# A two-layer block on one core: VectorE makes the first sixteen low weight parts and the S5 output powers

## The chip, the core and the metric

One core of a Trainium2 chip runs the whole program; the times are device microseconds of one execution, and the profile is of one execution. TensorE is PE, VectorE is DVE, ScalarE is ACT, GpSimd is POOL, and SP issues most DMAs.

## What is computed

A block of 1024 tokens and 1024 channels: a norm, a wide projection into retention and an S5 state space, cross attention over 256 memory tokens, and a second layer with four mixers and a feed-forward. The change touches the prologue and the part around the S5 tables:

```
h    = rms_norm(x, norm1_g)                      # 8 tiles of 128 tokens: x0..x7
m    = rms_norm(mem, norm_mem_g)                 # 2 tiles: m0, m1
ka   = m @ xa_wk;   va = m @ xa_wv               # "xk", "xv"
u    = h @ w_in[:, 3072:4096];  qk, v, ... = h @ w_in[...]
abar = exp(dt*(a_re + i*a_im));  f = (abar-1)/a  # S5 parameters
tables: abar^j * f*b  (input powers XPW), abar^(i+1) * c  (output powers CPW), j,i = 0..7
x    = scan over chunks of 8 tokens with these tables; y = tables applied to u and to the states
```

## The kernel before

Every product of the projections is made of three: each fp32 operand is split into a high part (rounded to fp32r) and a low part (the difference), and hi*hi + hi*lo + lo*hi are summed. A gemm is a list of units of 24 matmuls. In order: xk (8 units of 256 columns, weight blocks 0 and 1), xv (4 units of 512, blocks 2 and 3), u (16 units, blocks 4 and 5), qk (16 units, blocks 6 and 7), v, gret, gs5. I call them xk0..xk7, xv0..xv3, u0..u15, qk0...

**Weights.** A block of 512 columns comes in two halves of 1 MB, r = 2b and 2b+1 (`halves`). SP loads half r into RAW[r%2] as soon as the low part of half r-2 is made (semaphore `w_split`). POOL makes the high part W_HI (`pool_split`, L420); for the first half of block b it first waits until block b-2 has been multiplied (`mm_done`), because W_HI and W_LO have two slots. POOL also makes the low part W_LO (L426), except for the halves in DVE_HALVES = (0, 1, 2, 3, 4, 6, 8), which DVE makes (`dve_split_first`, L406). PE waits for both low parts of a block before its first unit.

**Norm tiles.** ACT squares a tile and takes the root, DVE scales it into XN, PE turns it (8 transposes, `pe_turn`), ACT copies the high part out of PSUM (`act_hi`, L649), DVE subtracts for the low part (`dve_lo`, L622). x6 and x7 go where the operand of m0 and m1 lies, so they are evicted after xv3.

**S5 tables.** DVE computes 32x128 parameters in small chained steps (here blocks A, B and C), PE turns them, DVE makes the input powers in four slices of eight rounds (four instructions a round; rounds are chained), and POOL the output powers CPW likewise (`pool_s5_tables`). PE turns the input powers (`bt0`..`bt15`, four to a slice, shown as pairs of 8 transposes at L1042) and makes one matmul group R per slice (L1051, L1055); SP stores CPW to cc_d after each slice, and the next slice of output powers waits for that store. After the last slice SP stores the Toeplitz rows (toep_d), loads eight small columns, and only then loads u back for the scan (`sp_s5_in`, U8): DVE regroups it (URq), PE turns it ("turn 0", L1108) between qk4 and qk5.

**Order.** Each engine runs in order. The order is made when the program is built: `together` merges generators by the number each yields, `paced(stage, start, step)` scales these numbers. Numbers are ranks, not waits: an instruction that waits holds up all behind it on its engine.

Of the kernel before, what the change touches and what calls it, by code (L numbers as in the profile page):

```python
# [132 lines left out]
def build(nc, I, out):  # L133
# [263 lines left out]
    DVE_HALVES = (0, 1, 2, 3, 4, 6, 8)  # L397
    BOTH_HALVES = 10

    def dve_split_first(dve, times):  # L400
        for r, time in zip(DVE_HALVES, times):
            b, half, width = halves[r][3], halves[r][4], halves[r][6]
            ks = slice(4 * half, 4 * half + 4)
            yield time
            dve.wait_ge(*w_hi(r + 1))
            nc.vector.tensor_tensor(W_LO[:, b % 2, ks, 0:width], RAW[:, r % 2, :, 0:width],  # L406
                                    W_HI[:, b % 2, ks, 0:width].bitcast(F32), ALU.subtract)\
                .then_inc(*w_split.by(1))
# [136 lines left out]
    def act_norm_tiles(act, q, start, ready, turned_too=True, free={}):  # L545

        for i in range(TT + 3):
            if i < TT:
                yield start + i + 1.1
                act.wait_ge(*ready(i))  # L550
                act_square(act, q, i)
            if 1 <= i <= TT:
                yield start + i + 1.2
                act_norm_root(act, q, i - 1)
            if turned_too and i >= 3:
                yield start + i + 1.3
# [20 lines left out]
    def dve_norm_tiles(dve, q, chain, start):  # L577

        for i in range(1, TT + 3):
# [12 lines left out]
            if i >= 3:  # L592
                yield start + i + 1.3
                dve_lo(dve, q, i - 3)
# [116 lines left out]
    T34 = at("T34", "x", 28672, [P, 2, 2, SLP, SP_])  # L711
# [28 lines left out]
    XK_START, XK_UNIT, XV_START, XV_UNIT = 18.0, 2.95, 42.0, 5.5  # L740
# [7 lines left out]
    def bt_time(n):  # L748

        return 3.6 + 3.7 * (n // 4) + (0.0, 0.05, 1.0, 1.05)[n % 4]  # L750

    def sp_first(sp):
        sp.dma_start(X[:, MEM_TILE:TT, :], rows_of(I["mem"][0])).then_inc(*x_in.by(16))
        for dst, src in (
                (w(0), I["s5_a_re"][0].rearrange("(q b) s -> q (b s)", b=2)),
                (w(1), I["s5_a_im"][0].rearrange("(q b) s -> q (b s)", b=2)),
                (PWA[:, 2, 0:2], I["s5_log_dt"].rearrange("a (q b) -> (a q) b", b=2))):
            sp.dma_start(dst, src).then_inc(*s5_in.by(16))
# [28 lines left out]
    def sp_s5_tables(sp):  # L787
        outs = [(bt_time(n) + 0.8, n, None) for n in range(2 * SLP)]
        outs += [(time, None, i) for i, time in enumerate((3.0, 9.0, 14.8, 18.8))]
        for time, n, i in sorted(outs, key=lambda x: x[0]):  # L790
# [5 lines left out]
            sp.wait_ge(*s5_cpw(4 * SC * (i + 1)))  # L796
# [36 lines left out]
    def dve_s5_params(dve, chain):  # L833
# [7 lines left out]
        V.memset(halfpi[:, :], math.pi / 2).then_inc(*s5_small.by(1))  # L841
        dve.wait_ge(*s5_in(S5_PARAMS))
# [7 lines left out]
        yield 18  # L850
# [16 lines left out]
        yield 28  # L867
# [20 lines left out]
        yield 53  # L888
        dve.wait_ge(*xn_full(turned_base(1) + TT))
        V.memset(ZER[:, :], 0.0).then_inc(*s5_rsb.by(1))  # L890

    def dve_s5_tables(dve, chain):
# [10 lines left out]
        yield 58.5  # L903
        dve.wait_ge(*s5_prm(1))
        dve.wait_ge(*s5_in(S5_LOADED))
        for i in range(NSL):
# [5 lines left out]
            yield 58.6 if i == 0 else 72.0 + i  # L912
# [7 lines left out]
            for e in range(SC):  # L920
                yield 60.0 + 2.4 * e if i == 0 else 72.0 + i
# [7 lines left out]
            if i >= 1:  # L929
                read_back(i - 1)  # L930
        read_back(NSL - 1)

    def pool_s5_tables(pool, i):

        G = nc.gpsimd
        if i:
            pool.wait_ge(*s5_out(32 * i))
        else:
            pool.wait_ge(*s5_prm(1))
            pool.wait_ge(*s5_cp(8))  # L940
            pool.wait_ge(*xn_turned(turned_base(1) + TT))
        shape, pairs = [P, 2, SLP, SP_], slice_pairs(i)

        def spread(k):
            return PRM[:, k, pairs].unsqueeze(1).unsqueeze(3).to_broadcast(shape)

        src = CP[:, :, pairs, :]
        for n in range(SC):
            made = 4 * (SC * i + n)
            G.tensor_tensor(T34[:, 0], src, spread(0), ALU.mult).then_inc(*s5_cpw.by(1))  # L950
            G.tensor_tensor(T34[:, 1], src, spread(6), ALU.mult).then_inc(*s5_cpw.by(1))
            pool.wait_ge(*s5_cpw(made + 2))
            G.tensor_tensor(CPW[:, 0, :, n, :], T34[:, 0, 0], T34[:, 1, 1], ALU.subtract).then_inc(*s5_cpw.by(1))
            G.tensor_tensor(CPW[:, 1, :, n, :], T34[:, 0, 1], T34[:, 1, 0], ALU.add).then_inc(*s5_cpw.by(1))
            pool.wait_ge(*s5_cpw(made + 4))
            src = CPW[:, :, :, n, :]

    def act_first(act):

        yield 5  # L960
# [10 lines left out]
    def act_s5_params(act):  # L971
        yield 4
        act.wait_ge(*s5_in(S5_PARAMS))
        act.activation(PWA[:, 3, 0:2], PWA[:, 2, 0:2], ACT.Exp).then_inc(*s5_act.by(1))
        yield 12.5
# [4 lines left out]
        yield 54.5  # L980
# [8 lines left out]

    def act_s5_tables(act):  # L990
# [8 lines left out]
    def pe_first(pe):  # L999
# [6 lines left out]
        for t in range(TT - 2):  # L1006
            yield 28 + 3.6 * t
            pe_turn(pe, 1, t)
        yield 48
        pe.wait_ge(*s5_small(4))  # L1010
        pe.wait_ge(*op_lo_done(turned_base(1) + TT - 3))
# [10 lines left out]
        yield 54.1  # L1022
        pe.wait_ge(*s5_prm(1))
        pe_turn(pe, 1, TT - 2)
        yield 60
        pe.wait_ge(*s5_cp(8))
        pe_turn(pe, 1, TT - 1)

    def pe_s5_tables(pe):
        T = nc.tensor  # L1030
        for n in range(2 * SLP):
            i, XPW = n // 4, XPW2[n // 4 % 2]
            yield bt_time(n)
            if n == 0:
                pe.wait_ge(*op_lo_done(turned_base(1) + TT))
# [45 lines left out]
    def sp_s5_in(sp):  # L1081
        yield 3
# [57 lines left out]
    def dve_s5_in(dve):  # L1140
        dve.wait_ge(*s5_cpw(16 * SC))
# [1827 lines left out]
    with nc.Block() as block:  # L2969
        @block.sync  # L2970
        def _(sp):
            sp_first(sp)
            together(paced(sp_weights_steps(sp, 2 * gemms["gret"].first_block + 4, gemms["u"].first_block), 4, 1),
# [47 lines left out]
        def _(pool):  # L3021
            pool_split(pool, 0, 10)
            pool_s5_tables(pool, 0)
            pool_split(pool, 10, 12)
            pool_s5_tables(pool, 1)
            pool_split(pool, 12, 14)
            pool_s5_tables(pool, 2)
            pool_s5_tables(pool, 3)
            pool_split(pool, 14, len(halves))
# [115 lines left out]
```

## Time and profile before

| | us |
|---|---|
| median of 3 runs (lowest, highest) | 2821.3 (2816.11, 2836.09) |
| the profiled execution, its time | 2821.98 |
| its span, first to last instruction | 2820.2 |
| PE busy in the span | 2589.4 (92%) |
| DVE busy | 1160.4 (41%) |
| ACT busy | 573.0 (20%) |
| POOL busy | 701.1 (25%) |
| granted PE clock, share of full | 0.952 |

Busy shares are over the whole span; a change in one stage is read from that stage's windows, its chain of waits, and the engines' timelines.

### The profile page before, as it was taken

Reading aid. Unit: us, or ns where it says so; the run is one execution under the profiler, and the core shown is the slowest. Engines: PE = TensorE matmul, PEld = TensorE weight load, DVE = VectorE, ACT = ScalarE, POOL = GpSimd, SP = SyncE. Lnnn points to the kernel's source line nnn. Section 1 sums busy time; section 2 is a strip of 40 time slices with the busy share of each in tenths; the row PEclk is TensorE's granted clock in tenths of the full one; section 3 lists DMA queues with packets and bytes.
Section 4 is the critical chain, followed back from the end, with each engine's and each line's share of the span. In section 5 each row is a group of like instructions: output and inputs, shape, how many; then the busy total and the mean of one; then the engine's idle time right before and its main releaser. Section 6 shows DMA issues by size and latency. Waiting matters only on the chain.

```text
span 2820.2 us, 36467 instructions
## 1 busy us (share of the span) xinstructions
PE 2589.4 (92%) x15202; PEld 2131.8 (76%) x15202; DVE 1160.4 (41%) x1950; ACT 573.0 (20%) x901; POOL 701.1 (25%) x323
## 2 busy tenths in 40 slices
PE   5699999999898999989989698877989999999998
PEld 5588888877676778887877686655768888888887
DVE  7690258752677534041612233554142222222223
ACT  4111112113211002140423223444020000000002
POOL 2584323230022124111212110001122222333230
PEclk9899999999998999999999898888989999999999
DMA  7445442234345451522323341013211111111101
GB/s 246 129 158 174 139 146 80 107 100 154 104 157 184 159 196 63 194 79 82 116 91 102 101 148 57 32 47 109 68 45 45 45 45 45 45 46 58 59 22 60
DMA packets 225844, 284.64 MB, mean 101 GB/s; under 512 B 30801, under 2 KB 143410, under 8 KB 225714
## 3 DMA queue, kind: packets, MB, share of 16 engines
q1 hardware_dynamic: 193458, 234.41, 25.8%
q10 hardware_dynamic: 32256, 48.35, 4.6%
q8 instruction: 100, 1.64, 0.2%
q14 instruction: 30, 0.25, 0.0%
HBM read 200.83 MB, written 81.89 MB: 100 GB/s over the span
## 4 chain that ended last, share of the span: by engine, by line
PE 78%; DVE 10%; DMA 3%; ACT 3%; issue 2%; POOL 2%; SPq 1%; ACTq 0%; DVEq 0%; POOLq 0%
PE PS L460 22%; PE PS L2861 17%; PE PS L463 14%; PE PS L2878 8%; PE PS L1242 2%; PE PS L1240 1%; POOL W_LO L426 1%; PE PS L1579 1%; PE PS L1778 1%; PE PS L1798 1%; PE PS L637 1%; PE PS L1578 1%; DVE T L923 1%; DMA LAS<-st_d 1%; DVE T L924 1%
## 5 line engine op out<-in xcount | busy, mean ns | idle before, releaser
L420 POOL TENSOR_SCALAR W_HI<-RAW 128x2048 fp32r<-128x2048 f32 (+1 forms) x66 | 132.1, 2002 | 1450.7 <-PE PS L460 566.6
L460 PE MATMUL PS<-W_HI,OP_HI 128*128 128x512 f32 (+1 forms) x1184 | 309.2, 405 | 19.7 <-issue 9.2
L460 PE MATMUL PS<-W_LO,OP_HI 128*128 128x512 f32 (+1 forms) x1184 | 288.7, 386 | 0.0
L460 PE MATMUL PS<-W_HI,OP_LO 128*128 128x512 f32 (+1 forms) x1184 | 286.4, 384 | 0.0
L426 POOL TENSOR_TENSOR W_LO<-RAW,W_HI 128x2048 fp32r<-128x2048 f32 (+1 forms) x59 | 272.7, 4622 | 43.3 <-DVE W_LO L406 38.6
L460 PEld LDWEIGHTS PS<-W_HI,OP_HI 128*128 128x128 f32 x1184 | 223.6, 197 | 67.5 <-issue 15.5
L460 PEld LDWEIGHTS PS<-W_LO,OP_HI 128*128 128x128 f32 x1184 | 221.9, 190 | 45.3
L460 PEld LDWEIGHTS PS<-W_HI,OP_LO 128*128 128x128 f32 x1184 | 219.0, 188 | 43.7
L463 PE MATMUL PS<-OP_HI,W_HI 128*128 128x512 f32 (+1 forms) x768 | 196.1, 400 | 11.2 <-DVE W_LO L406 6.8
L484 ACT ACTIVATE OST<-PS 128x512 f32<-128x512 f32 (+2 forms) x164 | 94.5, 577 | 540.8 <-PE PS L463 272.0
L2934 DVE TENSOR_TENSOR AB<-PS,GSB 128x512 f32<-128x512 f32 x44 | 30.4, 691 | 390.7 <-ACT GSB L2917 390.7
L2861 PE MATMUL PS<-OP_HI,W_HI 128*128 128x512 f32 x704 | 176.0, 392 | 14.0 <-POOL W_LO L2843 14.0
L463 PE MATMUL PS<-OP_HI,W_LO 128*128 128x512 f32 (+1 forms) x768 | 185.9, 385 | 0.0
L463 PE MATMUL PS<-OP_LO,W_HI 128*128 128x512 f32 (+1 forms) x768 | 183.8, 382 | 0.0
L2861 PE MATMUL PS<-OP_HI,W_LO 128*128 128x512 f32 x704 | 174.7, 390 | 0.0
L463 PEld LDWEIGHTS PS<-OP_HI,W_HI 128*128 128x128 f32 x768 | 143.5, 197 | 40.2 <-DVE W_LO L406 7.2
L2861 PE MATMUL PS<-OP_LO,W_HI 128*128 128x512 f32 x704 | 173.9, 389 | 0.0
L463 PEld LDWEIGHTS PS<-OP_HI,W_LO 128*128 128x128 f32 x768 | 143.5, 193 | 28.7
L2861 PEld LDWEIGHTS PS<-OP_HI,W_HI 128*128 128x128 f32 x704 | 132.9, 189 | 41.8 <-POOL W_LO L2843 14.3
L463 PEld LDWEIGHTS PS<-OP_LO,W_HI 128*128 128x128 f32 x768 | 141.4, 190 | 27.5
L2841 POOL TENSOR_SCALAR W_HI<-RAW 128x2048 fp32r<-128x2048 f32 x22 | 43.3, 1967 | 459.3 <-PE PS L2861 374.8
L2943 DVE TENSOR_TENSOR X<-X,PS 128x512 f32<-128x512 f32 x176 | 119.6, 686 | 91.3 <-PE PS L2878 91.3
(427 smaller groups left out, 3670.7 us busy)
## 6 DMA issues: line engine op xcount, KB each, us to landing
RAW<-in_w_in SPq DMA_DIRECT2D x28, 1024.0 KB, 5.3
RAW<-in_w_gate_up SPq DMA_DIRECT2D x44, 512.0 KB, 4.7
RAW<-in_w_out SPq DMA_DIRECT2D x12, 1024.0 KB, 7.7
RAWD<-in_w_down SPq DMA_DIRECT2D x11, 1024.0 KB, 4.9
x_d<-X SPq DMA_DIRECT2D x2, 4096.0 KB, 16.4
X<-x_d SPq DMA_DIRECT2D x2, 4096.0 KB, 14.0
ptok_d<-OST ACTq DMA_DIRECT2D x24, 256.0 KB, 2.0
pch_d<-OST ACTq DMA_DIRECT2D x24, 256.0 KB, 2.0
```

Source lines behind the costliest of these rows:

```text
L420: nc.gpsimd.tensor_scalar(hi, raw, 1.0, 1.0, ALU.mult, ALU.mult).then_inc(*w_hi.by(1))
L426: nc.gpsimd.tensor_tensor(W_LO[:, b % 2, 4 * half:4 * half + 4, 0:width], raw, hi.bitcast(F32), ALU.subtract).then_inc(*w_split.by(1))
L460: ins = nc.tensor.matmul(PS[:, bank, 0:width], act_part[:, k, (g.tile0 + a) * P:(g.tile0 + a + 1) * P], w_part[:, slot, k, 0:width], start ...
L463: ins = nc.tensor.matmul(PS[:, bank, 0:width], w_part[:, slot, k, a * P:(a + 1) * P], act_part[:, k, g.tile0 * P + h * HALF:g.tile0 * P + ...
L484: act.activation(OST[:, s % 4, 0:width], PS[:, unit_bank[g.first + n], 0:width], func)\
L637: ins = nc.tensor.transpose(PS_T(turn_bank(n))[:, c, :], XN[:, t % 2, c * P:(c + 1) * P], ident)
L1242: ins = T.matmul(o, SCAN[lo:lo + 64, c, 4 * q + g // 2, 0:NCH], CY2[b][lo:lo + 64, g // 2, c, :], start=False, stop=c == 1)
L2841: G.tensor_scalar(hi, raw, 1.0, 1.0, ALU.mult, ALU.mult).then_inc(*ff_whi.by(1))
L2861: ins = nc.tensor.matmul(PS[:, bank, :], w[:, 0, k, m * 256 + f * P:m * 256 + (f + 1) * P], x[:, k, th * HALF:(th + 1) * HALF], start=n == ...
L2878: ins = nc.tensor.matmul(PS[:, 4 + v % 4, :], a[:, f, t * P:(t + 1) * P], w[:, f, c * HALF:(c + 1) * HALF], start=n == 0 and f == 0, stop= ...
L2934: V.tensor_tensor(AB[:, u % 2, :], PS[:, 2 * (u % 2) + 1, :], GSB[:, u % 2, :], ALU.mult)\
L2943: V.tensor_tensor(X[:, t, c * HALF:(c + 1) * HALF], X[:, t, c * HALF:(c + 1) * HALF], PS[:, 4 + v % 4, :], ALU.add).then_inc(*ff_x.by(1))
```

## The change

- DVE_HALVES becomes the first sixteen halves; POOL only makes high parts until then. Halves 0 to 9 are placed in the prologue by a list of ranks, 10 to 15 between the S5 tables (`dve_low_part`).
- The output powers move from POOL to DVE (`outputs`), placed after the input powers of the following slice.
- The three parameter loads move from SP's queue to ACT's, ahead of everything there. A Sqrt on a constant is put ahead of the squares of m0 and m1.
- The ranks of the norm tiles are spread (5.2 a tile from 6.4, before 3.6 from 15), x6 and x7 are turned before xv2 and xv3 and evicted after xv3 by a later rank; the parameter turns and the c turns move behind u0; parameter blocks B, C and the two memsets, bt, the stores of cc_d and the weight loads get new ranks.

```diff
-    DVE_HALVES = (0, 1, 2, 3, 4, 6, 8)
-    BOTH_HALVES = 10
+    DVE_HALVES = tuple(range(16))
+    BOTH_HALVES = 17
+    def dve_low_part(dve, r):
+        ...
+        dve.wait_ge(*w_hi(r + 1))
+        nc.vector.tensor_tensor(W_LO[:, b % 2, ks, 0:width], RAW[:, r % 2, :, 0:width],
+                                W_HI[:, b % 2, ks, 0:width].bitcast(F32), ALU.subtract).then_inc(*w_split.by(1))
...
-                yield start + i + 1.3
+                yield start + i + 1.3 + (late if i - 3 in free else 0.0)
...
-    XK_START, XK_UNIT, XV_START, XV_UNIT = 18.0, 2.95, 42.0, 5.5
+    XK_START, XK_UNIT, XV_START, XV_UNIT = 19.0, 3.3, 46.0, 6.3
+    NORM_START, NORM_TILE, NORM_LATE = 6.4, 5.2, 2.4
     def bt_time(n):
-        return 3.6 + 3.7 * (n // 4) + (0.0, 0.05, 1.0, 1.05)[n % 4]
+        return (3.8, 6.8, 11.4, 16.2)[n // 4] + (0.0, 0.05, 1.0, 1.05)[n % 4]
 sp_first: the three loads of s5_a_re, s5_a_im, s5_log_dt go; act_first begins with them
 sp_s5_tables:
-        outs += [(time, None, i) for i, time in enumerate((3.0, 9.0, 14.8, 18.8))]
+        outs += [(time, None, i) for i, time in enumerate((8.6, 13.4, 18.2, 20.4))]
-            sp.wait_ge(*s5_cpw(4 * SC * (i + 1)))
+            sp.wait_ge(*s5_cpw(2 * SC * (i + 1)))
 dve_first:
         for t in range(2):
-            yield 6.8
+            yield 6.8 + t
             dve_norm_var(dve, 0, t)
-        for t in range(2):
-            yield 7.6 + t
             dve_norm_recip(dve, 0, chain, t)
 dve_s5_params: A at 5 (before 1), B at 40 (18), C at 62 (28),
   memset CPB at 51 (45.4), ZER at 64 (53), PRM copies at 80 (51)
 dve_s5_tables:
+        def outputs(i):
+            pairs = slice_pairs(i)
+            if i:
+                dve.wait_ge(*s5_out(32 * i))
+            else:
+                dve.wait_ge(*s5_cp(8))
+                dve.wait_ge(*xn_turned(turned_base(1) + TT))
+            ...
+            for n in range(SC):
+                chain(V.tensor_tensor(T12[:, 0], src, spread(0), MUL))
+                chain(V.tensor_tensor(T12[:, 1], src, spread(6), MUL))
+                V.tensor_tensor(CPW[:, 0, :, n, :], T12[:, 0, 0], T12[:, 1, 1], SUB).then_inc(*s5_cpw.by(1))
+                V.tensor_tensor(CPW[:, 1, :, n, :], T12[:, 0, 1], T12[:, 1, 0], ADD).then_inc(*s5_cpw.by(1))
+                dve.wait_ge(*s5_cpw(2 * (SC * i + n + 1)))
+                src = CPW[:, :, :, n, :]
         for i in range(NSL):
             ...   # input powers of slice i
             if i >= 1:
                 read_back(i - 1)
+                dve_low_part(dve, LOW_FIRST + 2 * i - 1)      # LOW_FIRST = 10
+                outputs(i - 1)
+            if i < NSL - 1:
+                dve_low_part(dve, LOW_FIRST + 2 * i)
         read_back(NSL - 1)
-    def pool_s5_tables(pool, i):
-        ...
+        outputs(NSL - 1)
 act_first:
+        yield 4
+        act.activation(st[:, 63:64], halfpi[:, :], ACT.Sqrt)
 pe_first:
-        for t in range(TT - 2):
-            yield 28 + 3.6 * t
+        for t in range(TT):
+            yield NORM_START + NORM_TILE * (t + 3.2) + 1.5
             pe_turn(pe, 1, t)
 pe_s5_tables: the parameter turns and the c turns now stand at rank 0.4, behind u0
 programs:
-            together(paced(sp_weights_steps(...), 4, 1),
+            together(paced(sp_weights_steps(...), 2.5, 1),
-            pool_split(pool, 0, 10)
-            pool_s5_tables(pool, 0)
-            ...
+            pool_split(pool, 0, len(halves))
-                     dve_split_first(dve, (12.2, 15.2, 22, 25, 34, 46, 58)),
+                     dve_split_first(dve, (9, 9.5, 24, 29.5, 35, 37.3, 47, 49.4, 58, 60.5)),
```

## Rows read from the trace of the kernel before

**Rows 1.** Windows by stage: us, busy time (count) per engine, granted clock, DMA share, GB/s

```profile
0.00:64.36 64.36, 35.53 (x241) 34.76 (x241) 51.52 (x76) 26.43 (x47) 16.69 (x12) 0.95 0.70 251
64.36:116.38 52.02, 30.49 (x146) 24.91 (x144) 29.06 (x25) 13.21 (x22) 16.56 (x7) 0.78 0.56 144
116.38:236.47 120.09, 118.73 (x575) 98.38 (x575) 95.07 (x138) 17.73 (x32) 103.73 (x137) 0.95 0.42 143
```

**Rows 2.** Chain that ended last, 60 to 120 us: start, us, what

```profile
77.63 4.50 POOL W_LO L426
...
97.34 1.03 ACT OP_HI L649
```

**Rows 3.** Groups by line, 0 to 116.38 us: count, busy, mean ns, idle before

```profile
L420 POOL TENSOR_SCALAR W_HI<-RAW 128x2048 fp32r<-128x2048 f32 x10 | 19.3, 1935 | 44.2 <-DMA RAW<-in_xa_wk 26.6 <-DMA RAW<-in_xa_wv 10.8 <-PE PS L463 3.8
...
L406 DVE TENSOR_TENSOR W_LO<-RAW,W_HI 128x2048 fp32r<-128x2048 f32 x7 | 15.8, 2276 | 0.0
...
L622 DVE TENSOR_TENSOR OP_LO<-PS,OP_HI 128x1024 fp32r<-128x1024 f32 x10 | 12.2, 1220 | 25.0 <-ACT OP_HI L649 25.0
...
L484 ACT ACTIVATE OST<-PS 128x256 f32<-128x256 f32 (+1 forms) x12 | 5.4, 450 | 11.7 <-PE PS L463 10.8 <-ACT OST L484 0.9
```

**Rows 4.** Timelines of DVE and ACT at the start: start us, us, instruction

```profile
9.16 1.93 DVE L816 TENSOR_SCALAR PWA<-PWA 32x128 f32<-32x128 f32 x1
...
11.80 1.28 ACT L543 ACT_TABLE_LOAD   x1 [2.84 <-DVE st L564]
13.10 0.30 ACT L543 ACTIVATE st<-st 128x1 f32<-128x1 f32 x2
```

**Rows 5.** PE's timeline: xk0, xk2, xk3 begin; u0, u1 begin

```profile
26.63 2.08 PE L463 MATMUL PS<-OP_HI,W_HI 128*128 128x256 f32 x8 [6.77 <-DVE W_LO L406]
...
34.94 1.12 PE L463 MATMUL PS<-OP_HI,W_HI 128*128 128x256 f32 x8
...
37.82 1.12 PE L463 MATMUL PS<-OP_HI,W_HI 128*128 128x256 f32 x8
...
116.38 3.75 PE L460 MATMUL PS<-W_HI,OP_HI 128*128 128x512 f32 x8 [9.20 <-issue]
...
124.09 1.98 PE L460 MATMUL PS<-W_HI,OP_HI 128*128 128x512 f32 x8
```

**Rows 6.** DVE's timeline: first and last of block B's 15 instructions; a scale

```profile
26.50 0.59 DVE L838 TENSOR_TENSOR PWB<-PWB 32x128 f32<-32x128 f32 x2
...
34.80 0.28 DVE L838 TENSOR_TENSOR PWB<-PWA 32x128 f32<-32x128 f32 x1
...
39.84 1.29 DVE L598 SCALAR_TENSOR_TENSOR XN<-X,st,GROW 128x1024 f32<-128x1024 f32 x1
```

**Rows 7.** DMA issues, 0 to 300 us: KB each, median us to landing

```profile
RAW<-in_xa_wv SPq DMA_DIRECT2D x4, 1024.0 KB, 5.7
```

**Rows 8.** Chain that ended last, 198 to 300 us: bt pair, u unit, unit behind R

```profile
206.00 0.87 PE PS L1042 x8
206.87 5.46 PE PS L460 x24
...
216.64 7.17 PE PS L460 x24
```

**Rows 9.** DVE's timeline: two rounds of input powers begin, POOL idle

```profile
207.20 0.42 DVE L923 TENSOR_TENSOR T<-XPWb,PRM 128x256 f32<-128x256 f32 x1
...
208.65 0.42 DVE L923 TENSOR_TENSOR T<-XPWb,PRM 128x256 f32<-128x256 f32 x1
```

**Rows 10.** Timelines of SP, POOL and PE at the end of the tables

```profile
207.97 1.76 SPq L798 DMA_DIRECT2D cc_d<-CPW  x2
...
216.61 0.62 POOL L950 TENSOR_TENSOR T<-CP,PRM 128x256 f32<-128x256 f32 x1 [11.04 <-DMA cc_d<-CPW]
...
241.45 7.20 SPq L804 DMA_DIRECT2D toep_d<-RSB  x8
...
265.36 0.66 PE L1108 MATMUL PS<-CONST,URq 128*128 128x128 f32 x4 [1.11 <-DVE URq L1150]
```

More of the change, by code:

```diff
@@ L543, in act_norm_root, with act_norm_tiles @@
         act.activation(st[:, o + 16 + t:o + 17 + t], st[:, o + 8 + t:o + 9 + t], ACT.Sqrt).then_inc(*st_b.by(1))
-    def act_norm_tiles(act, q, start, ready, turned_too=True, free={}):
+    def act_norm_tiles(act, q, start, ready, turned_too=True, free={}, late=0.0):
         for i in range(TT + 3):
@@ L575, in dve_scaled_inplace, with dve_norm_tiles @@
                                        ALU.mult, ALU.mult).then_inc(*inplace.by(1))
-    def dve_norm_tiles(dve, q, chain, start):
+    def dve_norm_tiles(dve, q, chain, start, late=0.0):
         for i in range(1, TT + 3):
@@ L592, in dve_norm_tiles @@
             if i >= 3:
-                yield start + i + 1.3
+                yield start + i + 1.3 + (late if i - 3 >= TT - 2 else 0.0)
                 dve_lo(dve, q, i - 3)
@@ L930, in dve_s5_tables @@
                 read_back(i - 1)
+                dve_low_part(dve, LOW_FIRST + 2 * i - 1)
+                outputs(i - 1)
+            if i < NSL - 1:
+                dve_low_part(dve, LOW_FIRST + 2 * i)
         read_back(NSL - 1)
-    def pool_s5_tables(pool, i):
[L935 to L956, printed above, removed]
-    def act_first(act):
+        outputs(NSL - 1)
+    def act_first(act):
+        for dst, src in (
+                (w(0), I["s5_a_re"][0].rearrange("(q b) s -> q (b s)", b=2)),
+                (w(1), I["s5_a_im"][0].rearrange("(q b) s -> q (b s)", b=2)),
+                (PWA[:, 2, 0:2], I["s5_log_dt"].rearrange("a (q b) -> (a q) b", b=2))):
+            act.dma_start(dst, src).then_inc(*s5_in.by(16))
+        yield 4
+        act.activation(st[:, 63:64], halfpi[:, :], ACT.Sqrt)
         yield 5
@@ L3034, in _ @@
             together(act_first(act), act_s5_params(act),
-                     paced(act_norm_tiles(act, 1, 0, lambda t: nx_in[t // 2](16), free={TT - 2: mm_done(gemms["xv"].end)}), 15, 3.6),
+                     paced(act_norm_tiles(act, 1, 0, lambda t: nx_in[t // 2](16), free={t: mm_done(gemms["xv"].end) for t in (TT - 2, TT - 1)}, late=NORM_LATE), NORM_START, NORM_TILE),
                      paced(act_gemm_store_steps(act, "xk", lambda b, a, h, w: ka_d[(4 * b + a) * P:(4 * b + a + 1) * P, :]),
@@ L3065, in _ @@
             together(dve_first(dve, chain), dve_s5_params(dve, chain), dve_s5_tables(dve, chain),
-                     dve_split_first(dve, (12.2, 15.2, 22, 25, 34, 46, 58)),
-                     paced(dve_norm_tiles(dve, 1, chain, 0), 15, 3.6))
+                     dve_split_first(dve, (9, 9.5, 24, 29.5, 35, 37.3, 47, 49.4, 58, 60.5)),
+                     paced(dve_norm_tiles(dve, 1, chain, 0, late=NORM_LATE), NORM_START, NORM_TILE))
             dve_s5_in(dve)
```

85 lines of the change are left out of this document (33 added, 52 removed).

## The prediction

> **What bounds the kernel now.** I read the windows by stage first, then the chain of waits of the prologue, then each engine's timeline with the build order beside it. The windows show where there is anything to win: from u0 on (116.4 us) PE is busy 118.7 of 120.1 us [rows 1], so moving work of other engines can't speed that stretch up, only break it. Before u0 PE is busy 35.5 of 64.4 us up to xv0 and 30.5 of the 52.0 between xv0 and u0 [rows 1]. That second stretch holds four units (21.8 us at 5.46, [rows 8]) and a few turns; the rest is a chain of waits: a POOL low part of 4.5 us ahead of xv2, and behind xv3 the evictions of x6 and x7 one after the other [rows 2]. POOL needs 4.5 us for a low part [rows 2], DVE 2.28 [rows 3].
>
> The profiled execution took 2822.0 us, the median of the runs is 2821.3: I add my differences to the latter. About 1% (28 us) is what a measurement of this kernel can tell from no change.
>
> **Up to xk0.** The Sqrt table load of 1.28 us stood between the variances and the roots of m0, m1 [rows 4]; the early Sqrt takes it off that path: 1.3. The low parts of r0, r1 (2 x 2.28) now stand before the low parts of m0, m1 (2 x 1.22), so that they fill DVE's wait for PE and ACT, and 2.1 less lies behind it [rows 3]. The parameter loads free SP and start early; DVE's block A is still hit by POOL's first conversion, as its step of 1.93 us was [rows 4]; I count nothing for them. xk0 begins at 26.6 - 1.3 - 2.1 = 23.2 [rows 5]. The Trainium skill, "ScalarE: Activation LUTs", What ACT_TABLE_LOAD costs, counts a drain of about 1.38 us with each load, about 2.66 in all. Here the root begins 0.02 us behind the load; by the page the move would be worth 2.7 and all that follows would come 1.4 earlier.
>
> **xk0 to xk4.** xk0 to xk2 took 11.2 us from cold [rows 5], with one turn (0.87, eight transposes as in a bt pair, [rows 8]) they end at 35.3. On ACT the high part of x0 stands behind the store of xk2: done at about 37.1 (1.03 for itself, [rows 2]; 0.45 for the store, [rows 3], and about as much for its issue). On DVE its low part (38.3) stands ahead of the low part of r3. xk3's end (38.2) releases POOL's conversion of r4, which locks DVE out for 1.9, as in [rows 4]. Low r3 ends at 38.4 + 1.9 + 2.3 = 42.6: xk4.
>
> **xk4 to xv0.** Low r3's end frees the buffer for r5: 5.7 to land [rows 7], 1.9 to convert [rows 3], so 50.2; DVE's low r5 waits for it (52.5), and behind it stand variance, reciprocal and scale of x3 (1.5, [rows 6]): 54.0. Turn, xk7 (2.9, [rows 5]): 57.8. This frees a slot, and POOL converts r6 and r7 just when DVE runs block B: 8.6 us before, two of its steps blocked, so 5.3 clean [rows 6]; begun at about 55 and blocked for 3.8 it ends at 64. Scale and turn of x4 stand behind B on DVE and ahead of xv0 on PE: xv0 at 66.5, against 64.4 [rows 1]. So far nothing is won.
>
> **xv0 to u0.** Now the parts are at hand: a cold start (7.7 for a unit instead of 5.46, [rows 5, 8]) 2.3, four units 21.8, three turns 2.6, and 1.3 where x7's scale waits on DVE behind low r8, whose conversion xv1's end releases. 28.0 instead of 52.0: u0 begins at 94.5, 21.9 earlier. The evictions of x6 and x7 are hidden under u0 (two of 1.03 and two of 1.22 behind xv3, under 5.46). Bounds: if no conversion hits DVE on the path and r5 is not late, u0 comes at 87; if each of five more conversions costs 1.9, at 104.
>
> **u0 to u15.** 16 units 87.4, six bt pairs 5.2, three R at 4.3 (from the unit's end, 206.87 + 5.46, to 216.64) 12.9, two groups of parameter turns 1.7, three units behind an R at 7.17 instead of 5.46, 5.1 [rows 8]: 112.3. A round of powers takes DVE 1.45 with POOL idle [rows 9], so a slice 11.6. The first input slice can begin 8.5 behind u0's start and, with two conversions in it, ends at 24; PE comes to bt0 at 23.5. The second half of block 5 (low r11, for u8) is ready some 11 us early, input slice 3 (the third) 10 us early. u15 ends at T = 94.5 + 112.3 + 0.5 = 207.3.
>
> **Behind u15: two new waits.** Low r14 stands on DVE ahead of the last input slice. Half 14 opens block 7, and POOL may convert it only when block 5, u15 included, is multiplied. So DVE, done with its second output slice at about T - 25, idles until T. Then: conversions of r14 and r15 (3.9) and low r14 (2.3) T + 6.2; the slice's diagonal 0.9 and powers 11.6, T + 18.7. PE does qk0 (T + 5.5) and stands at bt12 until T + 18.7: **13.2 us**. Queued behind: all PE work.
>
> Behind it on DVE: read-back and low r15 2.7, third output slice 11.6, T + 33.0. SP stores it to cc_d; before, the next output slice began 8.6 after such an issue [rows 10]: T + 41.6 (R of slice 4, whose read-back also stands there, is done at T + 38). Fourth output slice T + 53.2. Then SP: store 1.8, and from the first toep store to turn 0 it took 23.9 us (241.45 to 265.36, [rows 10]: eight stores, eight columns, the load of u, its landing, the regroup), all of it unchanged: turn 0 at T + 78.9. PE, from T + 18.7: two pairs 1.7, qk1 and qk2 10.9 and a cold start 2.3, R 4.3, qk3 7.2, qk4 5.5: there at T + 50.6. It waits **28 us**. Before, this tail ran on POOL beside DVE's input powers, and PE met it 1.1 late [rows 10].
>
> **Sum.** Turn 0 at 207.3 + 78.9 = 286.2, against 265.4: +20.8; the next unit is cold, +2.3. From there the order is the old one and PE-bound: +23, 2844. Counted by parts: 13.2 + 28.3 + two cold starts of 2.3, less the 21.9 won, 24, the same within 1 us. With u0 at 87 it is 2837, at 104, 2854; the store landing in 5 instead of 8.6 takes 3.6, a queue filled by 1 MB just ahead of the toep stores adds up to 3.
>
> **Rivals.** (1) The forecast, 2831 to 2856: 0.55. (2) Faster side: the last input slice is ready when PE comes to bt12, so that the tail starts early and neither wait arises; then the 22 us stay: 2799, at u0 = 87, 2792. It decides at one point, whether the conversion of r14 can run before u15 ends; for it speaks that bt12 was given a rank close behind qk0, against it the slot rule of `pool_split`, and that DVE takes its list in order. 0.12. (3) The first wait comes, the second is mostly hidden: of SP's 23.9 only 7.2 are the toep issues [rows 10], and 16.7 go to the columns, the load of u and its landing, behind a full queue; were half of that the queue's, and the third store landed in 5, PE would wait some 12 us less: 2832, with u0 at 87 some 2825, and 2820 if the fourth R is early too. 0.13. (4) The prologue wins little: DVE, busy 51.5 of the first 64.4 us [rows 1], gets the low part of r5 there and of r7 and r9 soon behind, and every conversion lands in its steps; u0 at 104 to 116 and the two waits as above: 2854 to 2866. 0.20. That the low parts do not move is excluded by the list; that the parameters "begin at once" may be true and worth nothing, as A is not on the path once r1's conversion is awaited.
>
> **How the numbers follow.** Likeliest is (1), 2844; its own range 2831 to 2856. Over 8 in 10: down into (3) and up into (4), 2815 to 2860. Slower by over 1% (above 2849.5): the 0.20 of (4) and 0.11 of (1), 0.31; faster by over 1% (below 2793): the low end of (2), 0.05; within 1%: 0.64.
>
> **What would show it.** In the new profile: u0 between 87 and 104; a PE gap of about 13 us in front of the first turns (L1042) behind qk0, released by DVE's input powers, with DVE idle ahead of a low part before it; a second gap of about 28 us in front of turn 0, released by the regroup; SP's chain of cc_d, toep_d and columns in the chain that ended last. Wrong I would be if low r14 ran before u15, if the tables' rounds took 2.5 us instead of 1.45, or if DVE became so late that PE also waits at bt0 to bt8.

## The result and the profile after

The changed kernel took 2844.89 us (median of 4 runs, 2842.42 to 2853.09), the kernel before 2822.49 in the same rounds: a ratio of 1.0091, interval 1.0065 to 1.0117. The forecast was 2844, within 1% with the highest chance. The profiled execution took 2842.65, its span is 2840.9.

The windows by stage, columns as in [rows 1]. The first edge is where the old kernel began xv0 (the new one does at 66.76); the others are the new kernel's: u0 at 94.33, the end of u15 at 212.90, turn 0 at 288.18.

```profile
64.36:94.33 29.97, 28.00 (x129) 23.26 (x129) 24.42 (x32) 5.99 (x11) 3.80 (x2) 0.91 0.35 105
94.33:212.90 118.57, 115.83 (x551) 96.05 (x550) 74.92 (x184) 22.21 (x39) 7.62 (x4) 0.93 0.45 149
212.90:288.20 75.30, 34.89 (x171) 28.72 (x169) 40.16 (x104) 5.57 (x10) 3.79 (x2) 0.75 0.47 136
```

The first line is the gain: from xv0's stage to u0 the old kernel needed 52.02 us with PE busy for 30.49 [rows 1], the new one 29.97 with PE busy for 28.00. The third line is the loss: PE works 34.89 of 75.30 us. The old kernel was PE-bound at the end of its tables; this is its window from its last R to just behind turn 0:

```profile
236.47:272.50 36.03, 34.37 (x163) 28.26 (x162) 1.39 (x4) 4.19 (x7) 10.96 (x3) 0.95 0.79 223
```

DVE is busy for only 40.16 of the 75.30 us, so DVE is not full either: PE stands for DVE, and DVE's longest waits there end with a DMA's landing (15.03 us for the toep_d stores, 9.35 for u).

PE's timeline after (start, us, instruction, and in brackets the wait before it and who ended it):

```profile
25.85 2.05 PE L465 MATMUL PS<-OP_HI,W_HI 128*128 128x256 f32 x8 [4.79 <-DVE OP_LO L624]
...
87.91 1.09 PE L639 MATMUL PS<-CONST,XN 128*128 128x128 f32 x8 [1.19 <-DVE XN L600]
...
94.33 1.98 PE L462 MATMUL PS<-W_HI,OP_HI 128*128 128x512 f32 x8
...
144.73 1.62 PE L1039 MATMUL PS<-CONST,XPWb 128*128 128x128 f32 x8 [2.75 <-ACT BTa L1000]
...
231.01 1.97 PE L1039 MATMUL PS<-CONST,XPWb 128*128 128x128 f32 x8 [12.79 <-DVE XPWb L942]
...
288.18 1.11 PE L1105 MATMUL PS<-CONST,URq 128*128 128x128 f32 x4 [27.62 <-DVE URq L1146]
```

xk0 came 0.8 us earlier than in [rows 5], u0 22.05 us earlier. The last two lines are the two new waits, 12.79 at bt12 and 27.62 at turn 0. Turn 0 stands 22.82 us behind that of [rows 10], and the median time grew by 22.40: the loss is complete when turn 0 starts.

DVE's timeline at the first wait, and the chain that ended last from there to turn 0:

```profile
214.96 3.91 DVE L404 TENSOR_TENSOR W_LO<-RAW,W_HI 128x2048 fp32r<-128x2048 f32 x1 [29.77 <-POOL W_HI L422]
```

```profile
212.94 1.93 POOL W_HI L422
214.96 3.91 DVE W_LO L404
219.88 0.44 DVE T L940
...
231.41 2.20 DVE W_LO L404
233.98 0.44 DVE T L915
...
245.51 6.14 DMA cc_d<-CPW
251.67 0.43 DVE T L914
...
264.27 1.35 SPq L801
...
281.60 6.08 DMA U<-u_d
287.70 0.44 DVE URq L1146
288.18 1.11 PE PS L1105 x4
```

In order: the high part of half 14 can be made only when u15 has been multiplied (212.9); DVE has stood for it for 29.77 us with the last slice's input powers queued behind it; then come those powers (L939, L940), low r15, the third output slice (L914, L915), its store's landing, the fourth output slice, SP's stores and loads, u's landing, the regroup, and turn 0. PE appears nowhere in it until the end.

### The profile page after: what moved, and what is told of

Same layout as the page of the kernel before. It is cut to its first block, busy times and chain, and to the rows that moved or that the text cites. A ratio compares the mean times of both kernels' runs of the same rounds, so it can differ in the third digit from the quotient of the medians.

```text
span 2840.9 us, 36470 instructions
## 1 busy us (share of the span) xinstructions
PE 2585.9 (91%) x15202; PEld 2128.6 (75%) x15202; DVE 1163.4 (41%) x2087; ACT 573.6 (20%) x902; POOL 586.6 (21%) x186
## 4 chain that ended last, share of the span: by engine, by line
PE 81%; DVE 8%; ACT 3%; DMA 3%; issue 2%; POOL 2%; SPq 1%; ACTq 0%; DVEq 0%; POOLq 0%
PE PS L462 25%; PE PS L2857 17%; PE PS L465 14%; PE PS L2874 8%; PE PS L1238 2%; PE PS L1575 1%; PE PS L1574 1%; PE PS L1236 1%; PE PS L1774 1%; PE PS L1794 1%; PE PS L639 1%; PE PS L2321 1%; PE PS L2303 1%; POOL W_LO L428 1%; DVE XN L600 1%
## 5 line engine op out<-in xcount | busy, mean ns | idle before, releaser
L428 POOL TENSOR_TENSOR W_LO<-RAW,W_HI 128x2048 fp32r<-128x2048 f32 (+1 forms) x50 | 232.5, 4650 | 4.2
L465 PEld LDWEIGHTS PS<-OP_HI,W_LO 128*128 128x128 f32 x768 | 142.8, 192 | 28.7
L2857 PEld LDWEIGHTS PS<-OP_HI,W_LO 128*128 128x128 f32 x704 | 133.0, 189 | 27.8
```

The costliest lines, as they stand in the source:

```text
L428: nc.gpsimd.tensor_tensor(W_LO[:, b % 2, 4 * half:4 * half + 4, 0:width], raw, hi.bitcast(F32), ALU.subtract).then_inc(*w_split.by(1))
L465: ins = nc.tensor.matmul(PS[:, bank, 0:width], w_part[:, slot, k, a * P:(a + 1) * P], act_part[:, k, g.tile0 * P + h * HALF:g.tile0 * P + ...
L2857: ins = nc.tensor.matmul(PS[:, bank, :], w[:, 0, k, m * 256 + f * P:m * 256 + (f + 1) * P], x[:, k, th * HALF:(th + 1) * HALF], start=n == ...
```

## The experiments

The theory: the changed prologue wins some 20 us at u0, and the tables on VectorE lose more than that, by order: (A) DVE takes its list in order, and the last slices stand in it behind a low part that can't begin, and then behind each other. The rivals: (B) DVE has too much work in this stage, whatever the order; (C) TensorE restarting slowly behind each wait is what costs, not the wait's length. All runs are edits of the changed kernel. Times are medians and each ratio is to runs of the kernel before in the same rounds; u0, turn 0 and the waits are from each run's profile:

| kernel | u0 | wait at bt12 | turn 0 | wait before it | time | ratio to before (interval) |
|---|---|---|---|---|---|---|
| before | 116.38 | none | 265.36 | 1.11 | 2822.49 | 1 |
| changed | 94.33 | 12.79 | 288.18 | 27.62 | 2844.89 | 1.0091 (1.0065 to 1.0117) |
| params_on_sp | 92.52 | 12.79 | 288.34 | 24.75 | 2850.68 | 1.0111 (1.0073 to 1.0149) |
| bt_stores_before_r12 | 92.08 | 12.79 | 282.20 | 28.46 | 2843.44 | 1.0075 (1.0051 to 1.0099) |
| low14_on_pool | 94.42 | none | 274.99 | 25.45 | 2831.86 | 1.0033 (1.0013 to 1.0053) |
| low14_after_slice4 | 93.56 | none | 275.73 | 27.04 | 2833.60 | 1.0032 (1.0013 to 1.0051) |
| slice4_earlier | 93.42 | none | 270.45 | 25.12 | 2829.44 | 1.0022 (1.0003 to 1.0041) |
| all_reordered | 94.31 | none | 257.30 | 12.53 | 2813.13 | 0.9973 (0.9955 to 0.9990) |
| columns_behind_u | 93.50 | 0.43 | 245.76 | 7.49 | 2805.54 | 0.9937 (0.9914 to 0.9960) |
| powers_on_pool | 93.30 | none | 248.12 | 1.30 | 2803.91 | 0.9938 (0.9915 to 0.9961) |
| powers_on_pool_5 | 93.78 | none | 248.69 | none | 2804.96 | 0.9938 (0.9917 to 0.9960) |
| prologue_lows_on_pool | 103.51 | none | 255.38 | none | 2814.68 | 0.9972 (0.9950 to 0.9994) |

**low14_on_pool.** The low parts of halves 14 and 15 go to GpSimd.

```diff
-    DVE_HALVES = tuple(range(16))
+    DVE_HALVES = tuple(range(14))
-                dve_low_part(dve, LOW_FIRST + 2 * i - 1)
+                if i < NSL - 1:
+                    dve_low_part(dve, LOW_FIRST + 2 * i - 1)
-            if i < NSL - 1:
+            if i < NSL - 2:
```

Expected: 

> Only the low parts of halves 14 and 15 go back to POOL; DVE's list loses them. Theory (two waits made by low r14 standing ahead of the last input slice): DVE goes straight from the second output slice (185 us) into the last input slice, which is ready at about 198, so the gap of 12.8 us in front of the turns behind qk0 is gone and the cold start with it. The second gap stays, some 24 us: the fourth output slice now waits for the R of slice 4 (behind qk2 by its rank) and for the third store (behind the last turns by its rank), turn 0 at about T + 60 instead of T + 75.5. Time 2827 to 2831, that is 14 to 18 below the changed kernel. Rival (DVE is simply too loaded by powers and low parts): less load of 4.6 us moves the time by 5 at most, 2839, and the first gap stays for the most part. Rival (the loss is the clock's, from PE's gaps anywhere): 2 to 4.

The wait at bt12 is gone, the one before turn 0 stays (25.45, expected 24), and the time is 0.9 us above the range given. PE's timeline of this kernel at bt12 and turn 0:

```profile
218.21 1.03 PE L1040 MATMUL PS<-CONST,XPWb 128*128 128x128 f32 x8
...
274.99 1.11 PE L1106 MATMUL PS<-CONST,URq 128*128 128x128 f32 x4 [25.45 <-DVE URq L1147]
```

bt12 follows the unit before it without a bracket: no wait. But this edit also takes two low parts of work from DVE, so (B) was not excluded by it; the next run does that.

**low14_after_slice4.** DVE keeps all sixteen low parts; only the place of r14's changes, to behind the last slice's input powers.

```diff
+            if i == NSL - 1:
+                dve_low_part(dve, LOW_FIRST + 2 * i - 2)
             if i >= 1:
                 read_back(i - 1)
-            if i < NSL - 1:
+            if i < NSL - 2:
                 dve_low_part(dve, LOW_FIRST + 2 * i)
```

Expected: 

> The changed kernel with one edit: VectorE makes the low part of half 14 behind the last slice's inputs instead of ahead of them, so the work on every engine is the same and only its order differs. Theory A (the first wait, 12.79 us at bt12, is VectorE's standing for 29.77 us at the low part of half 14 with the last slice's inputs queued behind it): the wait before bt12 falls below 3 us, while the second one, before turn 0, stays at 24 to 28 because the output powers still follow; turn 0 at 274 to 278, time 2829 to 2835. Theory B (VectorE has too much work, whatever its order): the wait comes back at another pair or before turn 0, the sum of the two waits stays near 40 and turn 0 at about 288, time 2840 to 2847.

DVE's timeline, and PE's, of this kernel:

```profile
214.23 3.91 DVE L404 TENSOR_TENSOR W_LO<-RAW,W_HI 128x2048 fp32r<-128x2048 f32 x1 [17.54 <-POOL W_HI L422]
```

```profile
217.34 1.03 PE L1041 MATMUL PS<-CONST,XPWb 128*128 128x128 f32 x8
...
275.73 1.12 PE L1107 MATMUL PS<-CONST,URq 128*128 128x128 f32 x4 [27.04 <-DVE URq L1148]
```

DVE still stands 17.54 us for half 14, but now the last slice's input powers are made before, and PE doesn't wait at bt12. Turn 0 and the time came as theory A gave them (274 to 278, 2829 to 2835). With the work of every engine unchanged, the first wait, and 11 us of the time (2844.89 to 2833.60), are the order's. That DVE idles 17.54 us in the same stretch speaks against (B) by itself.

**slice4_earlier.** On top of low14_on_pool, earlier ranks for the last slice.

```diff
-        return (3.8, 6.8, 11.4, 16.2)[n // 4] + (0.0, 0.05, 1.0, 1.05)[n % 4]
+        return (3.8, 6.8, 11.4, 13.8)[n // 4] + (0.0, 0.05, 1.0, 1.05)[n % 4]
-        outs += [(time, None, i) for i, time in enumerate((8.6, 13.4, 18.2, 20.4))]
+        outs += [(time, None, i) for i, time in enumerate((8.6, 13.4, 15.7, 17.6))]
```

Expected: 

> The changed kernel with the low parts of halves 14 and 15 on GpSimd (as in low14_on_pool) and, beyond that, the ranks of the last slice's bt pairs and of the third and fourth output stores moved up, so that VectorE's blocks of the last slice and its output powers are issued as soon as the round before is done. Counted from the end of round 15 (T). Theory A (the two waits come from the order in which VectorE makes the last slices' inputs and powers, one block behind the other): against low14_on_pool, whose turn 0 came at 274.99 with a wait of 25.45 before it, the tail ends some 15 to 17 us earlier: turn 0 at about 258 with a wait of 8 to 12, time 2811 to 2818. Theory B (VectorE is simply overloaded in this stage, so that order does not matter): turn 0 stays within 3 us of 275, time 2829 to 2835. Theory C (TensorE starts cold behind the waits and that is what costs): the time follows the clock in the rounds behind the gap and not the length of the gap; turn 0 moves but the time doesn't.

A miss: turn 0 moved by 4.5 us, not by 15 to 17, and lies between what A and B gave. The time moved by 2.4, which these intervals can't tell from nothing, and 2829.44 is in B's range. So this run doesn't speak for A; SP's queue and DVE's timeline show where the rest stayed:

```profile
211.67 27.12 SPq L795 DMA_DIRECT2D cc_d<-CPW  x4
...
241.64 4.73 SPq L801 DMA_DIRECT2D toep_d<-RSB  x8
...
246.98 10.08 SPq L1304 DMA_DIRECT2D PC<-in_ret_gn_g  x1
...
263.31 2.16 SPq L1091 DMA_DIRECT2D U<-u_d  x1
```

```profile
218.48 2.29 DVE L914 TENSOR_TENSOR T<-CP,PRM 128x256 f32<-128x256 f32 x1
220.81 2.01 DVE L915 TENSOR_TENSOR T<-CP,PRM 128x256 f32<-128x256 f32 x1
222.86 4.59 DVE L916 TENSOR_TENSOR CPW<-T 128x128 f32<-128x128 f32 x1
```

The last output slice's first round met three of POOL's four instructions on halves 14 and 15 and took 9.2 us (218.48 to 227.68) instead of 1.45 [rows 9]. Behind it SP still issued the last cc_d stores, the loads of halves 16 and 17, the eight toep_d stores and the columns, one of which held the queue for 10.08, all ahead of u's load at 263.31. The powers were done 10.3 us earlier than in low14_on_pool (237.77 against 248.08), but from there to turn 0 it took 32.7 us instead of 26.9: the way through SP's queue had grown by 5.8.

**all_reordered.** With slice4_earlier's edits, the two orders on SP: bt stores ahead of half 12's load, toep_d stores ahead of the last cc_d stores.

```diff
+        outs += [...] + [(16.5, None, None)]
...
+            if i is None:
+                sp.wait_ge(*s5_out(32 * (NSL - 1)))
+                sp.wait_ge(*s5_rsb(2 + NSL))
+                for k in range(SC):
+                    rows = SP_ * (k + 1)
+                    sp.dma_start(toep_d[0:rows, k, :], RSB[P - rows:P, :]).then_inc(*s5_out.by(16))
+                continue
...
-        yield 18.9
-        sp.wait_ge(*s5_rsb(2 + NSL))
...
-            together(paced(sp_weights_steps(...), 2.5, 1),
+            together((max(5.7, 2.5 + time) for time in sp_weights_steps(...)),
```

Expected: 

> The changed kernel with all mends of order at once: low parts of halves 14 and 15 on GpSimd, the last slice's ranks moved up, the stores of bt ahead of the load of half 12 on SyncE's queue, and the stores and loads of the Toeplitz rows ahead of the last powers' columns. The output powers and the other fourteen low parts stay on VectorE. Theory A: both waits nearly gone, end of round 15 at about 206, turn 0 at 243 to 250 with a wait of at most 4, time 2799 to 2807, so the move itself is then worth some 15 to 20 us against the kernel before. Theory B (VectorE overloaded): a wait of over 10 us stays somewhere between the first unit and turn 0, turn 0 at 258 or later, time 2812 or more.

The time is under that of the kernel before, 0.9973, with the output powers still on DVE. But turn 0 came 7 us later than A gave; by the bounds set in advance the wait (over 10 us) and the time (2812 or more) lie on B's side. SP's queue again:

```profile
233.93 1.00 SPq L802 DMA_DIRECT2D cc_d<-CPW  x2
...
237.78 1.01 SPq L1306 DMA_DIRECT2D PC<-in_s_glu_b  x1
238.83 5.27 SPq L1306 DMA_DIRECT2D PC<-in_ret_gn_g  x1
...
250.53 2.42 SPq L1093 DMA_DIRECT2D U<-u_d  x1
```

The powers are stored at 233.93, and u's load is issued 16.6 us later: 12.75 of these are the columns (237.78 to 250.53). That is neither DVE's load nor DVE's order, but SP's order, which theory A as stated left out. The next run takes it away.

**columns_behind_u.** As all_reordered, with each column's load behind one of the scan's loads.

```diff
-        yield 18.95
-        sp_columns(sp)
     def sp_columns(sp):
+        at_m = 22.5
         for dst, src in (...):
+            yield at_m
+            at_m += 1.05
             sp.dma_start(dst, src).then_inc(*pc_in.by(16))
-                     sp_s5_tables(sp), later(2 * TT, sp_s5_in(sp)))
+                     sp_s5_tables(sp), later(2 * TT, sp_s5_in(sp)), sp_columns(sp))
```

Expected: 

> As all_reordered, and the eight small columns, which there kept SyncE's queue for 12.7 us (237.78 to 250.53) between the last store of output powers and the load of u for the scan, are issued one by one behind that load. The output powers stay on VectorE. Theory A (the wait of 12.53 us that all_reordered still had before turn 0 is the way from the last powers through SyncE's queue to the load of u, of which the columns are most): u's load is issued at about 238, turn 0 comes at 244.5 to 247 with a wait of at most 2 us, time 2799 to 2806, level with powers_on_pool_5. Rival (the wait is for the transfers themselves, so that u lands no earlier behind fewer issues): turn 0 stays at 252 or later, time 2808 or more.

The chain that ended last, in this kernel:

```profile
231.17 5.39 DMA cc_d<-CPW
...
237.21 8.05 DMA U<-u_d
245.28 0.44 DVE URq L1147
245.76 1.11 PE PS L1106 x4
```

u's load was issued at 237.21, turn 0 came at 245.76 and the time was 2805.54, all three in A's ranges. Only the remaining wait was larger than given (7.49, not 2), as PE was done with the units ahead of turn 0 at 238.3 in this run, against 244.8 in all_reordered. What is left is the landing of the last powers' store (5.39), for which u's load waits since it overwrites their tile, and u's own (8.05). The time fell by 7.6 against all_reordered, less than the 11.5 of turn 0; the profile is of the shortest of six executions (2796.68). Theory B falls: with all four slices of output powers and fourteen low parts on DVE, turn 0 is 42 us earlier than in the changed kernel. (All sixteen low parts on DVE with the other mends was not run.)

**powers_on_pool and powers_on_pool_5.** The other half: the changed prologue alone. The output powers and low parts 10 to 15 go back to GpSimd, with their old ranks.

```diff
-    DVE_HALVES = tuple(range(16))
-    BOTH_HALVES = 17
+    DVE_HALVES = tuple(range(10))
+    BOTH_HALVES = 11
-                dve_low_part(dve, LOW_FIRST + 2 * i - 1)
-                outputs(i - 1)
-            if i < NSL - 1:
-                dve_low_part(dve, LOW_FIRST + 2 * i)
+    pool_s5_tables and the ranks of bt, cc_d, the weight loads and sp_s5_in as before
-            pool_split(pool, 0, len(halves))
+            pool_split(pool, 0, 10); pool_s5_tables(pool, 0); pool_split(pool, 10, 12); ...
```

Expected: 

> The changed prologue alone: low parts 0 to 9 on DVE, the new ranks of the norm tiles, the parameters on ACT; from half 10 on low parts and all output powers are on POOL again with the old ranks of turns, stores and weights. Theory (the prologue's part wins, the part behind u15 loses it): u0 at about 94 as in the changed kernel, the tables begin at 102 instead of 112, PE waits about 10 at the first turns since the shared rounds take 2.5 us, and from there the old course: turn 0 at about 255, no gaps of 13 and 28; 2810 to 2814. Rival (moving the low parts and norm tiles wins nothing that lasts): 2820 to 2825. Rival (the powers on DVE are what wins, and the prologue loses): above 2845.

And for the repetition in five rounds: 

> The same kernel as powers_on_pool, timed in five rounds beside all_reordered: the changed kernel's prologue (parameters on ScalarE's queue, first low parts on VectorE) with the output powers and the low parts of halves 10 to 15 on GpSimd as in the kernel before. Theory A (the changed prologue gains, the moved powers lose): again 2800 to 2808, 0.6 per cent under the kernel before, and all_reordered within 6 us of it. Rival (the first result of 2803.91 was a favourable draw of the part behind turn 0): 2812 to 2822, no difference from the kernel before.

Both times 0.9938, level with columns_behind_u (0.9937); all_reordered is 8.2 us above, not within the 6 expected. PE's timeline of powers_on_pool:

```profile
119.39 1.06 PE L1060 MATMUL PS<-CONST,XPWa 128*128 128x128 f32 x8 [2.61 <-DVE XPWa L943]
...
248.12 0.66 PE L1126 MATMUL PS<-CONST,URq 128*128 128x128 f32 x4 [1.30 <-DVE URq L1168]
```

Turn 0 is met 1.30 late, as in [rows 10] (1.11). I had expected 255 there, with a wait of about 10 at bt0 and 2810 to 2814; the wait was 2.61 and the time 6 us under that range. So the changed prologue is worth 17 us (265.36 to 248.12), and moving the powers and low parts 10 to 15 to VectorE, with the ranks that came with it, costs 40 (2804.96 to 2844.89). columns_behind_u got 39 of these back with the output powers and fourteen low parts left on VectorE.

**prologue_lows_on_pool.** As powers_on_pool, with the low parts of halves 5, 7 and 9 back on GpSimd too.

```diff
-    DVE_HALVES = tuple(range(10))
-    BOTH_HALVES = 11
+    DVE_HALVES = (0, 1, 2, 3, 4, 6, 8)
+    BOTH_HALVES = 10
...
+            if r not in DVE_HALVES:
+                continue
```

Expected: 

> As powers_on_pool, but the low parts of halves 5, 7 and 9 are made by GpSimd as in the kernel before, so that of the change's prologue only its order (ranks of the norm tiles, late evictions, parameters) is left. Theory P (the prologue's gain is VectorE's faster low parts, 2.3 instead of 4.5 us each): the three parts cost 2.2 each, u0 begins at 100 to 102 instead of 94.3, time 2811 to 2813, and with contention more. Rival Q (the gain is the order, since the three parts have room beside other work): u0 stays within 2 us of 94.3, time 2803 to 2807; and as VectorE no longer waits for half 5 in front of x3's scale, u0 may come up to 4 us earlier, 2800.

u0 came at 103.51, the time was 2814.68, 9.7 above powers_on_pool_5. P named the right cause and, without contention, too small a price (6.6). In POOL's, DVE's and PE's timelines of this kernel:

```profile
88.81 4.49 POOL L430 TENSOR_TENSOR W_LO<-RAW,W_HI 128x2048 fp32r<-128x2048 f32 x1 [2.22 <-DVE W_LO L404]
```

```profile
88.83 5.55 DVE L602 SCALAR_TENSOR_TENSOR XN<-X,st,GROW 128x1024 f32<-128x1024 f32 x1
```

```profile
94.44 1.97 PE L641 MATMUL PS<-CONST,XN 128*128 128x128 f32 x8 [5.45 <-DVE XN L602]
```

POOL's low part begins 0.02 us before x7's scale on DVE, and the scale takes 5.55 us instead of 1.29 [rows 6]; PE waits 5.45 for it. Of the 22 us by which u0 moved, the three low parts hold 9 to 10 (94.33 or 93.78 to 103.51), and what is left of the change in the prologue, its order, the other 12.9 (116.38 to 103.51).

**bt_stores_before_r12.** On SP, bt's stores ahead of the load of half 12 (the last two lines of all_reordered's diff, alone).

Expected: 

> Only the rank at which SP loads halves 12 and 13 moves from 2.55 to 5.7, behind the first stores of the turned input powers. In the changed kernel PE waits 2.75 us in front of the fifth turn for ACT's copy, which waits for a store that SP issues only behind half 13, for which SP waits until low r11. Theory: that wait and its cold unit (3.25 and 1.2 over 1.98) go, u15 ends 3 to 4 earlier, and all behind it comes 3 to 4 earlier: 2841. Rival (the time is set by the chain from low r14 on, which hangs on u15 too, so it must move by the same; or the store is late for another reason, the queue's backlog): no change, 2845, and the wait stays.

The wait of 2.75 at bt4 is gone; PE's timeline of this kernel at bt12 and turn 0:

```profile
224.16 1.97 PE L1039 MATMUL PS<-CONST,XPWb 128*128 128x128 f32 x8 [12.79 <-DVE XPWb L942]
...
282.20 1.11 PE L1105 MATMUL PS<-CONST,URq 128*128 128x128 f32 x4 [28.46 <-DVE URq L1146]
```

bt12 is 6.85 us earlier and turn 0 5.98, with both waits still there: what is won ahead of them only shifts them. 2.25 of it was there at u0 already, which this edit doesn't touch (equal prologues put u0 between 92.1 and 94.4 here); 4.6 is the edit's, a little more than the 3 to 4 expected. The time doesn't show it: the medians differ by 1.45, and with intervals of 0.25% (7 us) to either side neither nothing nor 6 us is excluded.

**params_on_sp.** The three parameter loads back on SP's queue, as before.

Expected: 

> Only the three parameter loads go back from ACT's queue to SP's, behind the memory tokens. In the changed kernel they were issued at 0.74 to 2.2 us on ACT and landed at 7.64, against 6.52 before. Theory (prologue is set further down, by low r3 and r5 and block B): the exponential begins 1 to 1.5 us earlier, xk0 at about 24.5 instead of 25.85, but xv0 and u0 move by less than 1: 2844, no measurable change. Rival (the first chain sets u0): u0 and the time move by the 1.5 to 2.5 that xk0 gains: 2842.

ACT's timeline of this kernel, then that of the changed one:

```profile
6.53 1.28 ACT L978 ACT_TABLE_LOAD   x1 [6.53 <-DMA PWA<-in_s_log_dt]
```

```profile
7.64 1.28 ACT L978 ACT_TABLE_LOAD   x1 [7.64 <-DMA PWA<-in_s_log_dt]
8.94 0.20 ACT L978 ACTIVATE PWA<-PWA 32x2 f32<-32x2 f32 x1
9.16 1.28 ACT L962 ACT_TABLE_LOAD   x1
```

Beginning "at once" on ACT's queue, the parameters landed 1.1 us later than from SP's. With them on SP, xk0 came at 24.32, against 25.85, u0 1.8 us earlier, which is within the scatter of equal prologues, bt12 0.9 earlier and turn 0 at 288.34, against 288.18: nothing of it is left at turn 0. Whether the gain at xk0 reaches u0 stays open. No gain in time either (1.0111).

**Theory C.** No run was made for it alone. Over the table the time follows turn 0: turn 0 22.8 later than before, time 22.4 more; 8.1 earlier, 9.2 less; 16.7 earlier, 17.3 less. It does so within 5 us in every run; the worst are params_on_sp (23.0 later, 27.7 more) and columns_behind_u (19.6 earlier, 15.7 less). Restarts cost something within that. The bt12 pair and the unit behind it took 7.8 us in the changed kernel (231.01 to 238.78), against 6.3 for the pair and unit of [rows 8]; turn 0 and its unit took 7.7 (288.18 to 295.88), against 6.0 before (265.36 to 271.34). That is some 3 us beside two waits of 40 together.

## Why the prediction was right

**The gain at u0: right in sum, wrong in its first step.** Forecast 94.5, measured 94.33. But xk0 was forecast at 23.2 and came at 25.85. What failed is the term put at nothing, "I count nothing for them" (the parameter loads), with its reason, that block A is not on the path. It is. DVE's timeline after, the first instruction of block A and the first variance behind it, then block A's beginning before:

```profile
9.25 1.59 DVE L840 COPY PWA<-PWA 32x128 f32<-32x128 f32 x1 [8.38 <-ACT PWA L978]
...
15.27 0.13 DVE L566 TENSOR_SCALAR st<-st 128x1 f32<-128x1 f32 x1
```

```profile
6.85 0.21 DVE L844 COPY PWA<-PWA 32x128 f32<-32x128 f32 x1 [5.97 <-ACT PWA L974]
```

The parameters landed 1.1 us later, and the Exp load of 1.28, which before ran while they were on their way, began only when they had landed (7.64): block A began 2.40 later. The squares of m0 and m1 on ACT, behind both table loads, were done at 12.87, and the variance still stood behind block A until 15.27. From block A's beginning to xk0 it took 16.60 us instead of 19.78: of the 3.4 forecast for the early Sqrt and the order of the low parts, 3.2 came. The root itself was free of its load (0.20 us at 15.50), as predicted. The Trainium skill, "ScalarE: Activation LUTs", What ACT_TABLE_LOAD costs, would have made the move of the Sqrt load worth 2.7; the trace after, like that before, has the next activation 0.02 us behind a load of 1.28 (7.64, 8.94), so the row decides against the added drain.

The error was cancelled two steps on, by luck. xk0 to xk2 with the turn took 11.0 instead of 12.1, and I had POOL's conversion of r4 ahead of low r3; DVE began low r3 (40.02) before POOL began (40.26), so xk4 came at 42.35, forecast 42.6. x3's scale ended at 54.03 (54.0), block B ended at 63.5 (64, with two steps of 1.86 blocked, as counted), xv0 at 66.76 (66.5), and x7's turn waited 1.19 (1.3). That u0 agrees to 0.2 us says little by itself: with the same prologue it came anywhere from 92.1 to 94.4.

**u0 to u15: the term that was mis-sized.** Forecast 112.8, measured 118.6. The forecast had half 11 and input slice 3 early, and PE waited for neither. The miss is the wait of 2.75 at bt4. The chain that ended last shows it:

```profile
135.24 2.29 DVE W_LO L404
...
137.55 0.37 SPq L387
...
137.96 5.94 DMA bct_d<-BTa
```

SP stood at the load of half 13, which waits for low r11, with bt's stores queued behind it; so ACT could not refill BTa, and PE could not turn bt4. The change gives the weight loads earlier ranks on SP, and the prediction didn't ask what then stands behind them. With it, the next unit took 6.74 instead of 5.46, and the R and the unit behind it (159.16 to 172.15) 1.5 more than forecast. With bt's stores first, bt12 stood 132.1 behind u0 (92.08 to 224.16) and not 136.7 (94.33 to 231.01): 4.6 of the 5.8 are SP's order.

**The first wait: right.** Forecast 13.2, measured 12.79, by the step given: low r14 waits on DVE for the conversion that u15's end permits, with the last input slice behind it. low14_after_slice4 shows that the place in the list is the cause. The point from which rival 2 was to decide fell as forecast.

**The second wait: right, 0.4 us off.** Forecast 28, measured 27.62; the tail from u15's end to turn 0 was 75.3, forecast 78.9. The 3.6 are the third output slice ending 0.8 sooner, the store's way back 6.6 instead of 8.6, and the last cc_d stores 1.1 instead of 1.8. From the first toep_d store to turn 0 the forecast of 23.9 was met to 0.1 (264.27 to 288.18), though the stores took 9.6 of it instead of 7.2, and the columns and u's way to turn 0 some 1.2 less each. PE came to turn 0 at 47.7 behind u15, forecast 50.6: both ends of the wait came some 3 us early, so it fits better than either.

So u15 came 5.6 late and the tail was 3.6 short, and turn 0, forecast at 286.2, came at 288.18. The 2.3 for a cold unit behind turn 0 (1.7 in the trace) doesn't show in the median, which grew by 22.40 against 22.82 at turn 0. The mechanism held; that the time fits to 1 us is partly these errors cancelling, which is luck. Of the rivals, (4), a prologue that wins little, did not come; (3), the queue holding half of SP's part, did not come in the changed kernel, but SP's queue matters as it said: all_reordered still lost 12.75 us to the columns.

## What to carry to other kernels

- Before moving work to an engine with idle time, ask when each piece *can* start. An engine that runs in order waits at the first piece that can't, and all behind it waits too: here DVE, 29.77 us. Moving one instruction behind a block won 11 us with the same work.
- A chain of producers, store, landing, load and consumer at the end of a stage costs its whole length when it starts late. Take each queue in it by itself: SP's small column loads held 12.75 us of it, and they had no haste.
- When a change has a winning and a losing half, time each alone. Here the halves were 17 us of gain and 40 us of loss, and 39 of the loss came back by order, with two low parts moved.

## What the runs showed of the hardware

- A short DVE instruction beside POOL can stand for nearly a whole POOL instruction. In slice4_earlier one of 0.29 us took 4.59 beside POOL's 4.60; in prologue_lows_on_pool a scale of 1.29 took 5.55. When DVE begins first, it is POOL that is stretched: the conversion at 40.26 took 3.81 instead of 1.90, with low r3 (2.28) unhurt.
- With small instructions on both engines neither is shut out, both are slower: in powers_on_pool a round of input powers took 2.54 us (106.62 to 109.16) beside POOL's output powers, in the changed kernel 1.45 without; POOL's round took 2.53 there (107.67 to 110.20), and 2.23 in the kernel before with DVE idle (218.84 to 221.07).
- The three small loads landed later from ACT's queue than from SP's (7.64 against 6.53 us), though they were issued from 0.74 us on, ahead of everything else there. Why was not tried.
